# The third product of the weight tiles moves to second place in two more projection rounds

## The chip, the cores and the metric

The kernel runs on one core of a Trainium2 chip. The metric is the device time of one launch in microseconds. The kernel before takes 2483.19 us, the median of three runs that lie between 2482.68 and 2483.34.

## What is computed

Two transformer blocks, one behind the other, on 256 tokens of width 2048, in float32. What the change touches are the projections into heads:

```python
h = rmsnorm(x, norm_attn[l])
proj = h @ w_in[l]                                    # first block
qa, ka, va, qb, kb, vb = jnp.split(proj, splits, axis=-1)
ya = dilated_attention(rope(qa), rope(ka), va)        # kind A
yb = diff_attention(rope(qb), rope(kb), vb, lam)      # kind B
x = x + jnp.concatenate([ya, yb], axis=-1) @ w_out[l]
...
rq, rk, rv, rg, mq, mk, mv, g_ret, g_moba = jnp.split(h @ w_in_2[l], split_at, axis=-1)
o_ret = retention(rotary(rq), rotary(rk), rv)         # kind R
o_moba = moba_attention(rotary(mq), rotary(mk), mv)   # kind M
```

Behind each projection stands a feed-forward layer, and the other large products are of the same kind: 256 tokens times a weight matrix.

## The kernel before

**Tiles and steps.** Every weight matrix is cut into tiles of 512 rows by 512 columns (1 MB). The program is a list of 576 steps, and a step multiplies one tile. For float32 accuracy a tile is split in two: ScalarE (ACT) writes the high part w_hi (L1377), VectorE (DVE) then writes the rest, w_lo = w_raw - w_hi (L1906), and TensorE (PE) adds three products, high by high (L855), low by high (L857) and high by low (L859), for each of four chunks of 128 rows. A full step does this for both halves of the tokens: 24 matmuls. A half step does it for 128 rows of tokens or of their sums: 12 matmuls.

**Buffers and queues.** A raw tile lands by DMA in one of four slots (w_raw), and w_hi and w_lo have four buffers each. ACT and DVE split the tile of step t+3 while PE is at step t. Each engine works its own list in order. SP issues the loads in a fixed order; each load waits until the slot's last tile has been split, or, where that tile was only needed for a sum, until the sum is made. PE waits for w_lo of a step before its first matmul. ACT waits, before it writes a w_hi buffer, for the step that read it last.

**Rounds.** The heads are projected in eight rounds of kinds A, A, B, B, R, R, M, M. Rounds 1, 2, 6 and 7 project keys and queries together with a scheme that saves one product of eight (7 half steps and 4 full ones, a *unit*), and then the values with four full steps v0 to v3. In the unit P1, P2 and P3 multiply a tile as it was loaded; P4, P5, P6 and P7 multiply a difference of tiles, which DVE makes in place in w_raw first (L1881); G2, G3 (keys) and U2, U3 (queries) are full steps. P1 and P7 and P6 accumulate in one bank of misc; the results of the keys lie in one pair of banks of acc, those of the queries and P3 and P5 in the other.

The tile of P5 is made from the tiles of P1 and another, that of P6 from that of P5 and the tile of P3, that of P7 from the tile of P3 and another. DVE makes the sums of P5 and P6 ahead of the w_lo of the step before them, that of P7 ahead of the w_lo two steps before (`two_ahead`).

**The order in a unit** is written by hand, in two versions:

```python
ORDER_PAIR = "P1 G2 P5 U2 P3 P6 U3 P7 G3 P2 P4".split()
ORDER_PAIR_P3 = "P1 P3 P5 G2 P6 G3 P7 U2 U3 P2 P4".split()
P3_ROUNDS = (1, 7)
```

`pair_order` gives the second to the rounds of `P3_ROUNDS`. `plan_weights` derives the order of the loads and their slots from it, `plan_pairs` the pairs of banks, `attention_steps` and `rope_step` the steps behind which pieces of attention of the round before and the rotation of the queries run.

**Beside the steps.** The attention of a round is cut into pieces that hang on the steps of the stage behind it. Round 1's hang on D0 to D3, the four steps of the output projection that stand between rounds 1 and 2: there DVE does the softmax work (L2135, L2175, L2181) and adds the result of the step to x (L2027), both ahead of the split of the next tile. Round 5's (retention) hang on round 5's own steps and on three steps of round 6: behind the first ACT computes a gate, behind the second DVE normalises the result ret_o (L2104, L2112), and behind the third PE turns it with eight transposes (L900). PE waits there until ret_o is normalised.

Results of a unit are read by ACT and DVE (L1380 copies, L1940 and L1959 on DVE) into k_stage and qk_stage.

Of the kernel before, what the change touches and what calls it, by code (L numbers as in the profile page):

```python
# [68 lines left out]

UNIT_ROUNDS = (1, 2, 4, 5, 6, 7)  # L70
UNIT_MERGES = (0, 1, 2, 3)
P3_ROUNDS = (1, 7)
P5_FIRST = (("round", 2), ("round", 5))

def pair_order(stage):
    return ORDER_PAIR_P3 if stage[0] == "round" and stage[1] in P3_ROUNDS else ORDER_PAIR

# [102 lines left out]
def rope_step(r, j):  # L180

    if r in UNIT_ROUNDS and KIND[r] != "R":
        return STEP[("round", r), ("U3" if r in P3_ROUNDS else "P7", "P4")[j]]
    if (r, j) == (4, 1):
# [3 lines left out]
def attention_steps():  # L188

    def early(r, n):  # L190

        t0 = ROUND_T[r]
        if r not in UNIT_ROUNDS or KIND[r] == "R":
            return [t0 + k for k in range(n)]
        names = ("P3", "P6", "G3", "U2", "P2", "v0", "v1") if r in P3_ROUNDS else ("G2", "P3", "U3", "G3", "v0", "v1", "v2")
        return [STEP[("round", r), name] for name in names][:n]
# [2420 lines left out]
```

## Time and profile before

| | |
|---|---|
| median of 3 runs | 2483.19 us |
| the profiled execution | 2482.84 us, span 2481.0 us |
| PE busy | 2463.4 us, 99% of the span |
| DVE busy | 2105.0 us, 85% |
| ACT busy | 1518.1 us, 61% |
| mean granted TensorE clock | 0.999 of full speed |

A PE that is busy in 99% of the span leaves 18 us without a matmul. Round 2 runs from 181.1 us to 249.3 us of the span, round 6 from 1283.4 us to 1349.1 us. Starts of matmuls tell more than their durations: they are pipelined, so that one lasts 0.39 us while the next starts after 0.23 us. DVE's instructions overlap a little too: w_lo lasts 2.29 us, and the next one starts 2.20 us behind its start.

### The profile page before, as it was taken

Reading aid. Unit: us, or ns where it says so; the run is one execution under the profiler, and the core shown is the slowest. Engines: PE = TensorE matmul, PEld = TensorE weight load, DVE = VectorE, ACT = ScalarE, POOL = GpSimd, SP = SyncE. Lnnn points to the kernel's source line nnn. Section 1 sums busy time; section 2 is a strip of 40 time slices with the busy share of each in tenths; the row PEclk is TensorE's granted clock in tenths of the full one; section 3 lists DMA queues with packets and bytes.
Section 4 is the critical chain, followed back from the end, with each engine's and each line's share of the span. In section 5 each row is a group of like instructions: output and inputs, shape, how many; then the busy total and the mean of one; then the engine's idle time right before and its main releaser. Section 6 shows DMA issues by size and latency. Waiting matters only on the chain.

```text
span 2481.0 us, 28409 instructions
## 1 busy us (share of the span) xinstructions
PE 2463.4 (99%) x11260; PEld 2040.6 (82%) x11260; DVE 2105.0 (85%) x1717; ACT 1518.1 (61%) x1442; POOL 101.8 (4%) x95
## 2 busy tenths in 40 slices
PE   8999999999999999999999999999999999999998
PEld 7888888888888888888888888888888888888887
DVE  6878667899999999879688787877799999999997
ACT  6645555566666666665565565444566667766666
POOL 0000000000000000000000000000000000000000
PEclk9999999999999999999999999999999999999999
DMA  8546446677777777775455556557557777777775
GB/s 305 177 163 204 152 153 207 210 236 237 237 237 237 236 236 239 212 249 189 168 172 184 187 197 219 174 173 241 173 195 239 230 230 231 231 231 230 230 248 159
DMA packets 262580, 524.57 MB, mean 211 GB/s; under 512 B 9088, under 2 KB 9216, under 8 KB 262192
## 3 DMA queue, kind: packets, MB, share of 16 engines
q1 hardware_dynamic: 238688, 474.51, 55.9%
q0 software_dynamic: 22752, 46.55, 10.3%
q8 instruction: 90, 1.47, 0.2%
q10 hardware_dynamic: 1008, 1.68, 0.2%
q14 instruction: 42, 0.34, 0.0%
HBM read 478.67 MB, written 2.10 MB: 194 GB/s over the span
## 4 chain that ended last, share of the span: by engine, by line
PE 97%; DMA 1%; DVE 1%; ACT 0%; SPq 0%; issue 0%; ACTq 0%; DVEq 0%
PE acc L855 23%; PE acc L859 23%; PE acc L857 23%; PE misc L855 6%; PE misc L859 6%; PE misc L857 6%; PE acc L868 1%; PE acc L872 1%; PE acc L870 1%; PE misc L900 1%; DMA w_raw<-in_w_in 1%; PE misc L908 1%; PE misc L868 1%; PE misc L872 1%; PE misc L870 1%; PE misc L991 0%
## 5 line engine op out<-in xcount | busy, mean ns | idle before, releaser
L1906 DVE TENSOR_TENSOR w_lo<-w_raw,w_hi 128x2048 fp32r<-128x2048 f32 x475 | 1065.6, 2254 | 157.0 <-ACT w_hi L1377 155.6
L1377 ACT ACTIVATE w_hi<-w_raw 128x2048 fp32r<-128x2048 f32 x475 | 896.1, 1890 | 337.7 <-PE acc L859 234.5
L855 PE MATMUL acc<-w_hi,xt_hi 128*128 128x512 f32 x1132 | 447.1, 395 | 0.5 <-DVE w_lo L1906 0.4
L859 PE MATMUL acc<-w_hi,xt_lo 128*128 128x512 f32 x1132 | 441.3, 390 | 0.0
L857 PE MATMUL acc<-w_lo,xt_hi 128*128 128x512 f32 x1132 | 440.6, 389 | 0.0
L855 PEld LDWEIGHTS acc<-w_hi,xt_hi 128*128 128x128 f32 x1132 | 212.6, 188 | 45.0 <-issue 1.3
L859 PEld LDWEIGHTS acc<-w_hi,xt_lo 128*128 128x128 f32 x1132 | 212.4, 188 | 44.9
L857 PEld LDWEIGHTS acc<-w_lo,xt_hi 128*128 128x128 f32 x1132 | 212.7, 188 | 42.6
L1906 DVE TENSOR_TENSOR w_lo<-w_raw_more,w_hi 128x2048 fp32r<-128x2048 f32 (+1 forms) x99 | 222.2, 2244 | 29.8 <-ACT w_hi L1377 29.8
L1377 ACT ACTIVATE w_hi<-w_raw_more 128x2048 fp32r<-128x2048 f32 (+1 forms) x99 | 186.4, 1885 | 58.4 <-DVE w_raw_more L1877 15.8
L1881 DVE TENSOR_TENSOR w_raw<-w_raw 128x2048 f32<-128x2048 f32 x80 | 182.9, 2286 | 0.1
L855 PE MATMUL misc<-w_hi,xt_hi 128*128 128x512 f32 x452 | 178.7, 395 | 0.0
L859 PE MATMUL misc<-w_hi,xt_lo 128*128 128x512 f32 x452 | 176.3, 390 | 0.0
L857 PE MATMUL misc<-w_lo,xt_hi 128*128 128x512 f32 x452 | 176.0, 389 | 0.0
L1380 ACT ACTIVATE staged<-acc 128x1024 f32<-128x1024 f32 x80 | 82.4, 1030 | 116.0 <-PE acc L859 116.0
L855 PE MATMUL acc<-w_hi,h_hi 128*128 128x512 f32 x320 | 126.1, 394 | 0.0
L859 PE MATMUL acc<-w_hi,h_lo 128*128 128x512 f32 x320 | 124.9, 390 | 0.0
L857 PE MATMUL acc<-w_lo,h_hi 128*128 128x512 f32 x320 | 124.6, 389 | 0.0
L855 PE MATMUL acc<-w_hi,ht_hi 128*128 128x512 f32 x320 | 124.6, 389 | 0.0
L857 PE MATMUL acc<-w_lo,ht_hi 128*128 128x512 f32 x320 | 124.5, 389 | 0.0
L859 PE MATMUL acc<-w_hi,ht_lo 128*128 128x512 f32 x320 | 124.5, 389 | 0.0
L830 POOL DMA_DIRECT2D x<-staged x40 | 47.6, 1191 | 1290.1 <-ACT staged L1380 1276.0
(386 smaller groups left out, 4180.8 us busy)
## 6 DMA issues: line engine op xcount, KB each, us to landing
w_raw<-in_w_in SPq DMA_DIRECT2D x135, 1024.0 KB, 5.1
w_raw<-in_w_ffn_up SPq DMA_DIRECT2D x61, 1024.0 KB, 6.1
w_raw<-in_w_ffn_down SPq DMA_DIRECT2D x42, 1024.0 KB, 5.8
x<-staged POOLq DMA_DIRECT2D x80, 512.0 KB, 6.4
w_raw<-in_w_out SPq DMA_DIRECT2D x32, 1024.0 KB, 5.2
w_raw<-in_w_gate SPq DMA_DIRECT2D x32, 1024.0 KB, 6.6
w_raw<-in_w_down SPq DMA_DIRECT2D x32, 1024.0 KB, 7.0
w_raw<-in_w_up SPq DMA_DIRECT2D x27, 1024.0 KB, 5.2
```

The source lines that it names most:

```text
L830: pool.dma_start(x[:, :, n * N:(n + 1) * N], staged[k][:], accum_op=ALU.add).then_inc(staged_added[k], 16)
L855: nc.tensor.matmul(bank, hi[:, j, :], w_hi[:, t % RING, j, :], start=first and j == 0, stop=False, skip_group_check=shared)
L857: nc.tensor.matmul(bank, hi[:, j, :], w_lo[:, t % RING, j, :], start=False, stop=False, skip_group_check=shared)
L859: end = nc.tensor.matmul(bank, lo[:, j, :], w_hi[:, t % RING, j, :], start=False, stop=last and j == C - 1, skip_group_check=shared)
L868: nc.tensor.matmul(bank, hi[:, j, :], w_hi[:, t % RING, j0 + j, :], start=new and j == 0, stop=False, skip_group_check=True)
L870: nc.tensor.matmul(bank, hi[:, j, :], w_lo[:, t % RING, j0 + j, :], start=False, stop=False, skip_group_check=True)
L872: end = nc.tensor.matmul(bank, lo[:, j, :], w_hi[:, t % RING, j0 + j, :], start=False, stop=True, skip_group_check=True)
L900: end = nc.tensor.transpose(misc[:, banks[j // 2], (j % 2) * S + tok * P:(j % 2) * S + (tok + 1) * P], src[:, tok, j * P:(j + 1) * P], ide ...
L1377: nc.scalar.activation(w_hi[:, t % RING, rows], raw_tile(steps[t].slot)[:, rows], ACT.Copy).then_inc(hi_ready, 1)
L1380: return nc.scalar.activation(dst, src, func, scale=scale, **kw)
L1881: nc.vector.tensor_tensor(mine, other, mine, ALU.subtract).then_inc(sum_ready, 1)
L1906: nc.vector.tensor_tensor(w_lo[:, t % RING, rows], raw_tile(steps[t].slot)[:, rows], w_hi[:, t % RING, rows].bitcast(F32), ALU.subtract).t ...
```

## The change

Rounds 2 and 6 take the second order: P3 stands second, the three half steps P1, P3 and P5 come ahead of the first full step, and G3 moves ahead of U2 and U3.

```diff
-P3_ROUNDS = (1, 7)
+P3_ROUNDS = (1, 2, 6, 7)
```

What follows from the table. The loads of a unit come as P1's tile, P3's, P5's second one, G2, G3, U2, U3, P2's (before: P1's, G2, P5's second one, U2, P3's, U3, G3, P2's). The pairs of banks are swapped in both rounds and in all stages between them. The rotation of the queries hangs on U3, which is now last of the steps that they need (before: P7). The three pieces of round 5's attention in round 6 hang on P3, P6 and G3 (before: G2, P3 and U3). The number of instructions stays the same on each engine.

DVE around the start of round 2, from the addition of D3's result to x on; before:

```order
L2027 TENSOR_TENSOR x<-acc,x 128x2x512
L1906 TENSOR_TENSOR w_lo<-w_raw,w_hi 128x2048 x2
L1881 TENSOR_TENSOR w_raw<-w_raw 128x2048
L1906 TENSOR_TENSOR w_lo<-w_raw,w_hi 128x2048
L1881 TENSOR_TENSOR w_raw<-w_raw 128x2048
L1906 TENSOR_TENSOR w_lo<-w_raw,w_hi 128x2048 x3
```

The same place now:

```order
L2027 TENSOR_TENSOR x<-acc,x 128x2x512
L1906 TENSOR_TENSOR w_lo<-w_raw,w_hi 128x2048
L1881 TENSOR_TENSOR w_raw<-w_raw 128x2048
L1906 TENSOR_TENSOR w_lo<-w_raw,w_hi 128x2048
L1881 TENSOR_TENSOR w_raw<-w_raw 128x2048
L1906 TENSOR_TENSOR w_lo<-w_raw,w_hi 128x2048 x3
```

Before, the two w_lo behind the addition are P5's and U2's, then come the sum of P6, the w_lo of P3, the sum of P7, and the w_lo of P6, U3 and P7. Now they are: w_lo of P5, sum of P6, w_lo of G2, sum of P7, and the w_lo of P6, G3 and P7. The w_lo of the second step (G2 before, P3 now) stands ahead of these rows in both. The sums have moved up by one w_lo.

DVE in round 6, from the variance of the retention heads to the normalisation of ret_o; before:

```order
L2100 TENSOR_SCALAR head_var<-head_sumsq 128x4
L1906 TENSOR_TENSOR w_lo<-w_raw,w_hi 128x2048
L1881 TENSOR_TENSOR w_raw<-w_raw 128x2048
L1906 TENSOR_TENSOR w_lo<-w_raw,w_hi 128x2048
L1881 TENSOR_TENSOR w_raw<-w_raw 128x2048
L1906 TENSOR_TENSOR w_lo<-w_raw,w_hi 128x2048 x3
L2104 RECIPROCAL head_rstd<-head_sd 128x4
L2112 SCALAR_TENSOR_TENSOR ret_o<-ret_o,head_rstd,ret_gate 128x256 x4
```

The same place now:

```order
L2100 TENSOR_SCALAR head_var<-head_sumsq 128x4
L1881 TENSOR_TENSOR w_raw<-w_raw 128x2048
L1906 TENSOR_TENSOR w_lo<-w_raw,w_hi 128x2048
L1881 TENSOR_TENSOR w_raw<-w_raw 128x2048
L1906 TENSOR_TENSOR w_lo<-w_raw,w_hi 128x2048 x3
L1940 SCALAR_TENSOR_TENSOR qk_stage_92<-misc,rstd,qk_stage_92 128x512
L1906 TENSOR_TENSOR w_lo<-w_raw,w_hi 128x2048
L2104 RECIPROCAL head_rstd<-head_sd 128x4
L2112 SCALAR_TENSOR_TENSOR ret_o<-ret_o,head_rstd,ret_gate 128x256 x4
```

The rows are now: sum of P6, w_lo of G2, sum of P7, w_lo of P6, G3 and P7, the addition of P6's result to qk_stage, w_lo of U2, and then the normalisation. The normalisation now stands behind that addition and one more w_lo (before, it stood ahead of the addition). PE's eight transposes of ret_o follow it behind G3, the sixth step of the unit, where they stood behind U3, the seventh.

## Rows read from the trace of the kernel before

**Rows 1.** The page: busy time, the chain that ended last, DMA issues

```profile
PE 2463.4 (99%) x11260; PEld 2040.6 (82%) x11260; DVE 2105.0 (85%) x1717; ACT 1518.1 (61%) x1442; POOL 101.8 (4%) x95
...
PE 97%; DMA 1%; DVE 1%; ACT 0%; SPq 0%; issue 0%; ACTq 0%; DVEq 0%
...
w_raw<-in_w_in SPq DMA_DIRECT2D x135, 1024.0 KB, 5.1
...
w_raw<-in_w_gate SPq DMA_DIRECT2D x32, 1024.0 KB, 6.6
```

**Rows 2.** The waits of PE: us in total, times, longest us

```profile
PE acc L1160 <- DMA ident<-in_ident: 9.1, 1, 9.1
PE acc L855 <- DVE w_lo L1906: 0.4, 1, 0.4
```

**Rows 3.** Timeline of PE behind that wait: start us, us, what

```profile
46.33 0.50 PE L855 MATMUL acc<-w_hi,xt_hi 128*128 128x512 f32 x1 [0.39 <-DVE w_lo L1906]
46.67 0.40 PE L857 MATMUL acc<-w_lo,xt_hi 128*128 128x512 f32 x1
```

**Rows 4.** Timeline of PE, round 2: first matmuls of G2, P5, U2, v0

```profile
184.02 0.39 PE L855 MATMUL acc<-w_hi,xt_hi 128*128 128x512 f32 x1
...
189.46 0.39 PE L855 MATMUL acc<-w_hi,sa_hi 128*128 128x512 f32 x1
...
192.18 0.39 PE L855 MATMUL acc<-w_hi,xt_hi 128*128 128x512 f32 x1
...
222.10 0.39 PE L855 MATMUL acc<-w_hi,xt_hi 128*128 128x512 f32 x1
```

**Rows 5.** Timeline of DVE from the end of D2 into round 2

```profile
178.83 2.29 DVE L1906 TENSOR_TENSOR w_lo<-w_raw,w_hi 128x2048 fp32r<-128x2048 f32 x1
...
184.90 0.42 DVE L1914 TENSOR_TENSOR yt_lo<-misc,yt_hi 128x256 fp32r<-128x256 f32 x1 [1.24 <-ACT yt_hi L1380]
...
186.37 4.49 DVE L1906 TENSOR_TENSOR w_lo<-w_raw,w_hi 128x2048 fp32r<-128x2048 f32 x2
190.77 2.29 DVE L1881 TENSOR_TENSOR w_raw<-w_raw 128x2048 f32<-128x2048 f32 x1
```

**Rows 6.** Timelines of SP, ACT and DVE, round 2: load and split of G3

```profile
197.49 0.37 SPq L788 DMA_DIRECT2D w_raw<-in_w_in  x1
...
202.52 1.93 ACT L1377 ACTIVATE w_hi<-w_raw 128x2048 fp32r<-128x2048 f32 x1 [2.05 <-DMA w_raw<-in_w_in]
...
204.65 2.29 DVE L1906 TENSOR_TENSOR w_lo<-w_raw,w_hi 128x2048 fp32r<-128x2048 f32 x1
```

**Rows 7.** Timeline of PE, round 6: G2, U3, and the transposes behind U3

```profile
1286.33 0.39 PE L855 MATMUL acc<-w_hi,xt_hi 128*128 128x512 f32 x1
...
1305.37 0.39 PE L855 MATMUL acc<-w_hi,xt_hi 128*128 128x512 f32 x1
...
1310.82 1.03 PE L900 MATMUL misc<-ident,ret_o 128*128 128x128 f32 x8
```

**Rows 8.** Timeline of DVE, round 6: variance, normalisation of ret_o, addition of P6

```profile
1286.11 0.16 DVE L2100 TENSOR_SCALAR head_var<-head_sumsq 128x4 f32<-128x4 f32 x1
...
1304.35 0.17 DVE L2104 RECIPROCAL head_rstd<-head_sd 128x4 f32<-128x4 f32 x1
1304.56 1.67 DVE L2112 SCALAR_TENSOR_TENSOR ret_o<-ret_o,head_rstd,ret_gate 128x256 f32<-128x256 f32 x4
1306.15 0.74 DVE L1940 SCALAR_TENSOR_TENSOR qk_stage<-misc,rstd,qk_stage 128x512 f32<-128x512 f32 x1
```

**Rows 9.** Timeline of ACT, round 6: the copy of P5's result

```profile
1295.21 0.67 ACT L1380 ACTIVATE qk_stage<-acc,rstd 128x512 f32<-128x512 f32 x1
```

**Rows 10.** PE's first products, and the windows (granted clock behind POOL) of round 2

```profile
13.00 0.63 PE L846 MATMUL acc<-w_hi,xt_lo 128*128 128x512 f32 x1
13.43 0.63 PE L844 MATMUL acc<-w_hi,xt_hi 128*128 128x512 f32 x1
...
181.00:222.10 41.10, 41.10 (x184) 34.01 (x182) 39.31 (x36) 25.20 (x20) 0.00 (x0) 1.00 0.66 219
```

## The prediction

> **What bounds the kernel now.** I read the busy times and the chain that ended last first, then who PE waits for, then the two changed places on the timelines. PE is busy in 99% of the span and holds 97% of the chain [rows 1]. The list of its waits has two lines: 9.1 us at the start, before any product, and 0.4 us once for a low part w_lo [rows 2], at 46 us, far ahead of round 2 [rows 3]. So in rounds 2 and 6 PE runs without a wait. In round 2 its starts confirm it: a full step takes 5.44 us (184.02 to 189.46), a half step 2.72 us (189.46 to 192.18), and from the second step to v0 lie 38.08 us, which is 4 x 5.44 + 6 x 2.72 exactly [rows 4]. The same matmuls stand there afterwards. A new order can therefore win nothing in these two rounds; what is left to ask is whether DVE, whose low parts PE waits for, still arrives in time. Half steps are the tight ones: PE needs 2.72 us for one, while DVE needs 2.20 us for its w_lo and another 2.20 us for its difference of tiles (from 186.37 two w_lo start 2.20 us apart, and the next instruction stands at 190.77, all back to back [rows 5]).
>
> **Round 2, second step.** Up to the low part of the second step DVE's list is the same, so P3's is ready when G2's was, at 178.83 + 2.29 = 181.12 [rows 5], and P3 starts at 184.02 as G2 did [rows 4]. No wait.
>
> **Round 2, P5.** P3 is a half step, so PE is at P5 at 184.02 + 2.72 = 186.74; before, with G2 in between, it was there at 189.46 [rows 4]. P5's low part cannot move forward: it stands behind attention and the addition of D3, all of which hang on PE's pieces ahead of the unit, and ends at 186.37 + 2.29 = 188.66 [rows 5]. Before, that was 0.80 us early; now PE starts about 0.04 us behind it, at 188.70, a wait of 1.96 us. On resuming, the first matmul takes 0.34 us to the next one (46.33 to 46.67 [rows 3]) in place of 5.44 / 24 = 0.23, another 0.11 us. P5 ends at 188.70 + 2.72 + 0.11 = 191.53.
>
> **Round 2, G2.** DVE now makes the sum of P6 ahead of G2's low part: sum from 188.57, low part from 190.77 to 193.06 (the slots of the two instructions that stand there before [rows 5]). PE starts at 193.10: a wait of 1.57 us and 0.11 us to resume. G2 ends at 193.10 + 5.44 + 0.11 = 198.65.
>
> **Round 2, P6 and G3.** DVE goes on with the sum of P7 (192.97) and P6's low part (195.17 to 197.46); P6 does not wait and ends at 201.37. G3's tile now needs the slot that G2's tile leaves, so its load is issued at 193.08, when G2's low part is done. From issue to the start of w_hi on an idle ACT took 5.03 us (197.49 to 202.52), w_hi 1.93 us, and w_lo 2.29 us [rows 6]; the median landing of w_in tiles is 5.1 us [rows 1]. I take 5.05 us and 0.1 us between high and low part (at most 0.20, from 204.45 to 204.65 [rows 6], where DVE had other work too). G3's low part ends at 193.08 + 5.05 + 1.93 + 0.1 + 2.29 = 202.45, PE starts at 202.50: a wait of 1.13 us and 0.11 us. A tile that lands as late as the 6.6 us of w_gate [rows 1] would add 1.55 us; one that never bites would take 1.24 us off.
>
> **Round 2, the rest.** From there on DVE gets ahead: P7's low part ends about 204.7 against PE at 208.1, U2's about 207.6 against 210.8, and two full steps follow. The reading of both query banks now stands behind U3 (about 221.7), done by 223.1, and v0, which writes one of these pairs, is due at 227.1: 4 us of cover. Swapped pairs and slots, copies by ACT and the order of loads cost nothing by themselves; the banks that G2 needs are free once D3's result is added, which DVE does ahead of P5's low part. Sum of the round: 1.96 + 1.57 + 1.13 + 3 x 0.11 = **4.99 us**.
>
> **Round 6, products.** Here DVE is further ahead, and P5 does not wait. The sum of P6 follows the variance, which ends at 1286.27 [rows 8]; G2's low part then ends at 1290.7, while PE is there at 1286.33 + 2 x 2.72 = 1291.77 [rows 7]. G3's load, issued at 1290.7, gives a high part at 1297.7 and a low part at 1300.1 by the same durations; PE is due at 1299.93: 0.2 us.
>
> **Round 6, the transposes.** Behind G3 PE now turns ret_o. Without a wait it is there after P3, P5, G2, P6 and G3, 3 x 2.72 + 2 x 5.44 = 19.04 us behind 1286.33, at 1305.37, where U3 starts before [rows 7]. Before, it turned ret_o at 1310.82 [rows 7], 4.6 us behind its normalisation (1304.56 + 1.67 = 1306.23 [rows 8]). Now ACT copies P5's result (0.67 us [rows 9]) and splits P7's tile until 1300.2; DVE's low part of P7 ends at 1302.6, the addition of P6 takes about 0.7 us [rows 8], U2's low part ends at 1305.4, and reciprocal and normalisation take 1.88 us (1304.35 to 1306.23 [rows 8]): ret_o is ready at 1307.2. PE waits **1.8 us**, in which the 0.2 us of G3 is contained. Everything behind it (U2's low part long there, two full steps) has cover.
>
> **The sum.** 4.99 + 1.8 = 6.8 us. The profiled execution took 2482.84 us, so it would take 2489.6; it lies 0.35 us under the median of the runs shown, which would become 2490.0. Nothing gives this back: PE has no later wait of any size [rows 2] that the delay could fill.
>
> **Rivals.**
> - *The transposes find ret_o ready* (B). Its chain has six links, and 1.8 us are gone if DVE and ACT run that much ahead of my sum. Then 4.99 us remain: 2488.2.
> - *G3 in round 2 is covered too* (E), if its load lands about 1.2 us faster than the row: 4.99 - 1.24 = 3.8, hence 2487.0. Against it: the row shows an undisturbed load.
> - *Later loads* (F): 6.6 us in both rounds: 6.8 + 2 x 1.55 = 9.9, hence 2493.1. For it: G3's and U2's loads are issued 2 us apart now.
> - *The clock* (C). PE now stops three times within 16 us. At the start, after 9.1 us of idling [rows 2], matmuls came every 0.43 us (13.00 to 13.43 [rows 10]), about twice the 0.23 us of the full 2.4 GHz, as at the lower level of 1.2 GHz. If all from 9.1 to 13.43 ran so, half of 4.3 us was lost; by that estimate a fall costs 2.2 us, and one to three of them give 2492.2 to 2496.6. Against it: after the wait at 46 us the first matmul took 0.34 us and not 0.43 [rows 3]; the granted clock of round 2 is 1.00 now [rows 10]. [...]
> - *Not slower* (D). If DVE came to P5's low part 3.6 us earlier (G2's low part would then end at 189.46, when PE is there), all three waits of round 2 are gone and only round 6's remain: 2485.0, within 0.2%. The place is DVE's idling ahead of 184.90; it is 1.24 us long [rows 5], too short by 2.4 us.
> - *That the order does not arrive on the engines* is excluded: DVE's rows under the change show both sums moved up.
>
> **How the numbers follow.** Forecast 66%, B 10%, E 6%, F 8%, C 5%, D 4%, faster 1% (nothing in PE's waits is there to be won). The likeliest is 2490.0. The range 2488.0 to 2492.7 holds the forecast, B, and the smaller half of F and C; E, D and the rest, some 17%, lie outside. About 0.2%, 5.0 us, is what a measurement can tell from no change; B lies on that line, so same is D + E + half of B, 15%, slower 84%.
>
> **What would show it.** In the changed profile PE should wait for w_lo at P5 (2.0 us), G2 (1.6) and G3 (1.1) of round 2, near 187, 192 and 201 us, and for DVE's ret_o near 1310 us (5 us later than in the sum above), 1.8 us; v0 of round 2 should start at 227.1 and not 222.10. Its list of waits should be some 6.5 us longer. It is wrong if P5 starts within 0.5 us of P3's end, if PE waits in steps I did not name, or if the matmuls behind the waits come every 0.43 us.

## The result, and the profile after

The changed kernel takes 2489.83 us (median of 9 runs, 2489.16 to 2490.06) against 2482.68 us before (9 runs, 2482.15 to 2483.43): 7.15 us more, a ratio of 1.0028 with a 95% interval of 1.0019 to 1.0037. Forecast were 2490.0 us, 2488.0 to 2492.7. The profiled execution of the changed kernel has a span of 2488.1 us, 7.1 us above the 2481.0 us of before.

The page of the changed kernel, busy times and the chain that ended last, to be laid beside [rows 1]:

```profile
PE 2465.8 (99%) x11260; PEld 2040.5 (82%) x11260; DVE 2105.0 (85%) x1717; ACT 1518.2 (61%) x1442; POOL 101.8 (4%) x95
...
PE 96%; DVE 2%; DMA 1%; ACT 1%; issue 0%; SPq 0%; DVEq 0%; ACTq 0%
```

DVE and ACT do the same work in the same time. PE has the same 11260 matmuls, but is busy 2.4 us longer, most of it in the slow matmuls shown below. DVE's share of the chain has grown from 1% to 2%. Who PE waits for (us in total, times, longest us), beside [rows 2]:

```profile
PE acc L1160 <- DMA ident<-in_ident: 9.2, 1, 9.2
PE acc L855 <- DVE w_lo L1906: 3.8, 5, 1.9
PE misc L900 <- DVE ret_o L2112: 1.2, 1, 1.2
```

The list is 4.7 us longer than before and not 6.5 us. Of its five waits for w_lo two lie in round 2, 1.91 us at P5 and 1.03 us at G3. The other three are of 0.2 to 0.5 us and stand outside rounds 2 and 6, at 40.08, 46.34 and 1455.63 us (the last is on no list of before, but the start there is only 0.05 us later against the matmul ahead of it, 0.54 in place of 0.49 us). One of the three waits of round 2 that were forecast is missing, that at G2. The timeline of PE shows what stands in its place (start us, us, what; round 2 of the changed kernel, beside [rows 4]):

```profile
184.03 0.39 PE L855 MATMUL acc<-w_hi,sa_hi 128*128 128x512 f32 x1
...
188.81 0.47 PE L855 MATMUL acc<-w_hi,sa_hi 128*128 128x512 f32 x1 [1.91 <-DVE w_lo L1906]
...
189.62 0.63 PE L855 MATMUL acc<-w_hi,sa_hi 128*128 128x512 f32 x1
190.05 0.63 PE L857 MATMUL acc<-w_lo,sa_hi 128*128 128x512 f32 x1
...
192.61 0.54 PE L857 MATMUL acc<-w_lo,sa_hi 128*128 128x512 f32 x1
...
193.23 0.45 PE L855 MATMUL acc<-w_hi,xt_hi 128*128 128x512 f32 x1
...
202.69 0.50 PE L855 MATMUL acc<-w_hi,xt_hi 128*128 128x512 f32 x1 [1.03 <-DVE w_lo L1906]
...
227.33 0.39 PE L855 MATMUL acc<-w_hi,xt_hi 128*128 128x512 f32 x1
```

P3 starts at 184.03 without a wait, P5 at 188.81 behind 1.91 us of waiting. Then its matmuls come 0.43 us apart (189.62 to 190.05), which is twice the 0.23 us that they take elsewhere. The windows of the same stretch give the granted clock (the figure behind POOL):

```profile
186.70:188.80 2.10, 0.21 (x1) 0.02 (x1) 2.10 (x2) 0.56 (x1) 0.00 (x0) 1.00 0.00 0
188.80:193.20 4.40, 4.39 (x12) 3.31 (x13) 4.40 (x3) 1.91 (x1) 0.00 (x0) 0.61 0.00 0
193.20:199.00 5.80, 5.80 (x26) 4.79 (x26) 4.27 (x2) 1.36 (x2) 0.00 (x0) 1.00 0.85 288
```

The clock was at half, 1.2 GHz, from 189.51 to 192.93 us (3.41 us), which is the 0.61 of the middle window: (4.40 - 3.41 / 2) / 4.40. PE stood still in the window ahead and worked without a gap in this one. P5, a step of 2.72 us, took 4.42 us, to 193.23. What DVE did meanwhile, beside [rows 5]:

```profile
186.38 2.28 DVE L1906 TENSOR_TENSOR w_lo<-w_raw,w_hi 128x2048 fp32r<-128x2048 f32 x1
188.58 2.28 DVE L1881 TENSOR_TENSOR w_raw<-w_raw 128x2048 f32<-128x2048 f32 x1
190.78 2.28 DVE L1906 TENSOR_TENSOR w_lo<-w_raw,w_hi 128x2048 fp32r<-128x2048 f32 x1
...
200.34 4.49 DVE L1906 TENSOR_TENSOR w_lo<-w_raw,w_hi 128x2048 fp32r<-128x2048 f32 x2 [2.87 <-ACT w_hi L1377]
```

G2's low part ended at 190.78 + 2.28 = 193.06. PE had started P5 0.15 us behind the end of its low part (188.81 against 186.38 + 2.28 = 188.66), so G2 could not have started before about 193.2 in any case; the slow matmuls of P5 filled the time in which PE would have waited for it, and cost next to nothing beyond that. The tile of G3, beside [rows 6], on SP and ACT:

```profile
193.09 2.57 SPq L788 DMA_DIRECT2D w_raw<-in_w_in  x2
```

```profile
198.33 3.72 ACT L1377 ACTIVATE w_hi<-w_raw 128x2048 fp32r<-128x2048 f32 x2 [4.20 <-DMA w_raw<-in_w_in]
```

Its load goes out the moment that G2's low part is done, the high part starts 5.24 us later, and DVE's low part stands behind it (the 2.87 us above, put down to ACT's w_hi).

Round 6, beside [rows 7] and [rows 8]. PE at G3 and at the transposes of ret_o, then DVE's normalisation:

```profile
1305.42 0.50 PE L855 MATMUL acc<-w_hi,xt_hi 128*128 128x512 f32 x1
...
1312.38 1.09 PE L900 MATMUL misc<-ident,ret_o 128*128 128x128 f32 x8 [1.22 <-DVE ret_o L2112]
```

```profile
1310.66 1.67 DVE L2112 SCALAR_TENSOR_TENSOR ret_o<-ret_o,head_rstd,ret_gate 128x256 f32<-128x256 f32 x4
```

The normalisation ends at 1312.33 and PE turns its result from 1312.38. G3's delay is no wait of the list, as it is too short: P3 starts at 1291.56, G3 is due 13.60 us later, at 1305.16, and starts 0.26 us behind that. All of the rest of the kernel stands 7.1 us later than before, with no further difference.

**How late each step is.** A step's lateness is its start less the start of the second step (which is P3 here and never waits), less the 2.72 or 5.44 us of each step in between. It is the sum of all waits, slow restarts and slow matmuls up to there, in one number:

| round 2, us late at the start of | P5 | G2 | P6 | G3 | U2 |
|---|---|---|---|---|---|
| forecast | 1.96 | 3.64 | 3.75 | 4.88 | 4.99 |
| the changed kernel | 2.06 | 3.76 | 3.87 | 5.06 | 5.22 |

Round 6 adds 1.86 us: v0 of round 2 stands 5.23 us later than before, v0 of round 6 7.08 us.

### The profile page after: what moved, and what is told of

It is laid out like the page before. It is cut to its first block, busy times and chain, and to the rows that moved or that the text cites. A ratio compares the mean times of both kernels' runs of the same rounds, so it can differ in the third digit from the quotient of the medians.

```text
span 2488.1 us, 28407 instructions
## 1 busy us (share of the span) xinstructions
PE 2465.8 (99%) x11260; PEld 2040.5 (82%) x11260; DVE 2105.0 (85%) x1717; ACT 1518.2 (61%) x1442; POOL 101.8 (4%) x95
## 4 chain that ended last, share of the span: by engine, by line
PE 96%; DVE 2%; DMA 1%; ACT 1%; issue 0%; SPq 0%; DVEq 0%; ACTq 0%
PE acc L855 22%; PE acc L859 22%; PE acc L857 22%; PE misc L855 6%; PE misc L859 6%; PE misc L857 6%; PE acc L872 1%; PE acc L868 1%; PE acc L870 1%; PE misc L900 1%; DMA w_raw<-in_w_in 1%; PE misc L908 1%; PE misc L868 1%; PE misc L872 1%; PE misc L870 1%; DVE w_lo L1906 1%
```

## The experiments

Each is timed beside the kernel before, whose median was 2482.61 us beside round 2 alone, round 6 alone, the sum of P6 behind and the turning behind P7, and 2482.47 us beside the other four.

| | median us (range, runs) | against before | ratio, 95% interval |
|---|---|---|---|
| round 2 alone | 2488.08 (2487.21 to 2488.95, 11) | +5.47 | 1.0021, 1.0012 to 1.0030 |
| round 6 alone | 2484.60 (2483.73 to 2485.16, 11) | +1.99 | 1.0007, 0.9998 to 1.0016 |
| round 2, sum of P6 behind | 2485.76 (2485.19 to 2487.16, 11) | +3.15 | 1.0013, 1.0004 to 1.0022 |
| round 2, split early | 2488.64 (2487.88 to 2490.36, 9) | +6.17 | 1.0026, 1.0016 to 1.0035 |
| round 2, both moves | 2485.97 (2485.22 to 2487.14, 11) | +3.50 | 1.0014, 1.0005 to 1.0023 |
| round 6, turning behind P7 | 2482.75 (2482.44 to 2483.40, 11) | +0.14 | 1.0000, 0.9991 to 1.0009 |
| before, P5's low part twice | 2484.63 (2484.07 to 2485.74, 11) | +2.16 | 1.0008, 0.9999 to 1.0017 |
| before, P5's low part three times | 2489.04 (2487.97 to 2490.76, 7) | +6.57 | 1.0027, 1.0016 to 1.0038 |

The lateness of the steps in the profiles of those that change round 2:

| us late at the start of | P5 | G2 | P6 | G3 | U2 |
|---|---|---|---|---|---|
| round 2 alone | 2.06 | 3.75 | 3.84 | 4.84 | 4.97 |
| sum of P6 behind | 2.06 | 2.18 | 2.70 | 2.83 | 2.84 |
| split early | 0.00 | 3.75 | 5.47 | 5.47 | 5.47 |
| both moves | 0.00 | 1.96 | 3.13 | 3.22 | 3.28 |

### Each round alone

```diff
-P3_ROUNDS = (1, 2, 6, 7)
+P3_ROUNDS = (1, 2, 7)
```

> Round 2 alone takes the new order. If the two rounds cost what their own waits say, v0 of round 2 starts 5.2 us later than before (227.33 against 222.10 in the changed kernel) and nothing gives it back: 5.2 us over the kernel before. If instead the swapped pairs of banks and slots between the rounds cost time, more or less than 5.2 us, and round 6 alone does not make up the rest to 7.1 us.

```diff
-P3_ROUNDS = (1, 2, 6, 7)
+P3_ROUNDS = (1, 6, 7)
```

> Round 6 alone takes the new order. If the costs are those of the rounds' own waits: 1.9 us over the kernel before (0.4 us at G3, 1.4 us at the transposes), and PE waits once for ret_o, 1.2 us by the list of waits. If round 6's waits came from the delay of round 2 or from the swapped slots: no wait for ret_o and no difference.

Round 2 alone costs 5.47 us, round 6 alone 1.99 us (its interval just includes no change, so this size rests on its profile as well). Together that is 7.46 us, against 7.15 us for both at once; the difference is smaller than the ranges of the runs. In the profile of round 2 alone PE's clock did not fall. P5, then G2, on the timeline of PE:

```profile
188.19 0.47 PE L855 MATMUL acc<-w_hi,sa_hi 128*128 128x512 f32 x1 [1.90 <-DVE w_lo L1906]
...
192.60 0.47 PE L855 MATMUL acc<-w_hi,xt_hi 128*128 128x512 f32 x1 [1.40 <-DVE w_lo L1906]
```

and the window over P5's matmuls:

```profile
188.10:192.50 4.40, 3.01 (x12) 2.17 (x12) 4.40 (x3) 2.22 (x2) 0.00 (x0) 1.00 0.01 2
```

The granted clock is 1.00, PE is busy for 3.0 of 4.4 us, and the wait at G2 is there, 1.40 us long. In the changed kernel the same 12 matmuls filled the stretch at half clock. G2 is 3.75 us late here and 3.76 us there: whether the clock falls behind P5 makes no difference to G2's start, because DVE's low part sets it. The 0.25 us that lie between the two at U2 (4.97 and 5.22) come from G3's load, which took 5.01 us to the start of the high part here (192.48 to 197.49) and 5.24 us there.

Of round 6 alone the list of PE's waits has, beside the one at the start, these two:

```profile
PE misc L900 <- DVE ret_o L2112: 1.2, 1, 1.2
PE acc L855 <- DVE w_lo L1906: 0.2, 1, 0.2
```

The first is the wait at the transposes that was forecast. The second is not G3's: it stands at 1450.25 us, outside round 6. PE at G3, at the transposes and there:

```profile
1300.08 0.50 PE L855 MATMUL acc<-w_hi,xt_hi 128*128 128x512 f32 x1
...
1307.05 1.09 PE L900 MATMUL misc<-ident,ret_o 128*128 128x128 f32 x8 [1.23 <-DVE ret_o L2112]
...
1450.25 0.50 PE L855 MATMUL acc<-w_hi,xt_hi 128*128 128x512 f32 x1 [0.15 <-DVE w_lo L1906]
```

G3 is 0.14 us late without a listed wait (0.26 us in the changed kernel). Up to v0 round 6 adds 1.75 us here and 1.86 us there, so its cost does not come from the delay of round 2.

### Round 2 with the sum of P6 behind G2's low part

The first of the two moves takes away what the prediction gave as the cause of G2's wait: DVE makes the difference of tiles for P6 behind the low part of G2, where before the change it also stood behind a low part of a full step.

```diff
         def behind(t):
-            return t in UNIT_STEP and sums[t].name == "P4"
+            return t in UNIT_STEP and (sums[t].name == "P4" or UNIT_STEP[t] == (("round", 2), "P6"))
```

> As the new order in round 2 alone, but DVE makes the sum of P6 behind G2's low part, so that this is ready 2.2 us earlier, near 190.9 us. Theory A (G2 waits for its low part): G2 follows P5 at 191.6, G3 waits about 0.6 us, in all 2.9 us over the kernel before. Theory B (after its wait P5 runs at half the clock until 192.9, and that alone would hold G2 until 193.2): G2 still starts near 193.2, G3 does not wait any more, in all about 3.9 us over the kernel before, and the granted clock shows a stretch of 3.4 us at 0.5.

It is 2.3 us faster than round 2 alone. P5 is as late as ever, and G2 follows it without a wait, at 191.79. P6 now waits:

```profile
191.79 0.39 PE L855 MATMUL acc<-w_hi,xt_hi 128*128 128x512 f32 x1
...
197.75 0.47 PE L855 MATMUL misc<-w_hi,sa_hi 128*128 128x512 f32 x1 [0.37 <-DVE w_lo L1906]
```

The clock did not fall in this profile and not in that of round 2 alone, so the two differ by the place of the sum: standing ahead of G2's low part, it was the cause of G2's wait. Theory B needs a fall behind P5 and is not tried by this profile. It also held back G3: here the load of G3 goes out at 191.03, as G2's low part is done earlier, and G3 has no wait of its own (2.83 us late against P6's 2.70). The price is 0.37 us and the restart at P6, whose low part now comes behind two sums in a row; the expectation had a wait of 0.6 us at G3 instead.

### Round 2 with DVE's split ahead of the pieces of attention

P5's wait came, by the prediction, from attention and the addition of D3 standing ahead of P5's low part. This move lets DVE split P5's tile ahead of them.

```diff
             pair_of_columns(t, front=True)
-            if softmax_step(t):
+            late = not softmax_step(t) or t == DOWN_T[0] + 3
+            if not late:
                 pieces(t)
             split(t + LEAD)
-            if not softmax_step(t):
+            if late:
                 pieces(t)
```

> As the new order in round 2 alone, but at D3 DVE splits P5's tile ahead of the attention and the addition to x, so that P5's low part is ready near 183.4 us and P5 cannot wait. The work of DVE is the same, so G2's low part still ends near 193.1 us. Theory A (the end is set by the last late low part, G2's): PE waits 3.6 us at G2 in place of 2.0 at P5, and the time stays 5.2 us over the kernel before (5.0 to 5.3; more, up to 6.9, if the clock falls behind the longer wait and nothing hides it). Rival (each wait has its own price): 2.1 us less, 3.1 us over the kernel before.

P5 does not wait any more (its matmul at 186.47 is in step with the one before it), and the kernel is not faster for it, with 6.17 us against 5.47 us. G2 waits for all of it. PE behind P5, with the window over G2's first matmuls:

```profile
186.47 0.39 PE L855 MATMUL acc<-w_hi,sa_hi 128*128 128x512 f32 x1
...
192.94 0.58 PE L855 MATMUL acc<-w_hi,xt_hi 128*128 128x512 f32 x1 [3.58 <-DVE w_lo L1906]
193.32 0.63 PE L857 MATMUL acc<-w_lo,xt_hi 128*128 128x512 f32 x1
193.75 0.63 PE L859 MATMUL acc<-w_hi,xt_lo 128*128 128x512 f32 x1
```

```profile
192.90:196.60 3.70, 3.66 (x9) 2.91 (x10) 3.70 (x2) 0.21 (x1) 0.00 (x0) 0.54 0.68 223
```

G2 is 3.75 us late, exactly as in round 2 alone. What DVE has to do before G2's low part is the same in sum, whichever of it stands first: the two waits at P5 and G2 are one delay, which shows at G2 alone if P5 is served first. Of the two expectations the one that carries all of it over to G2 holds, and the one in which P5's part is won (3.1 us) falls. Here the clock fell behind the wait, with the matmuls 0.43 us apart, and nothing hid it at P6: G2's lateness of 3.75 us has grown to 5.47 us there, by 1.72 us with the restart. In exchange G3 found its low part ready, so at U2 only 0.50 us of that is left (5.47 against 4.97 us in round 2 alone).

### Both moves together

```diff
-            return t in UNIT_STEP and sums[t].name == "P4"
+            return t in UNIT_STEP and (sums[t].name == "P4" or UNIT_STEP[t] == (("round", 2), "P6"))
...
+            late = not softmax_step(t) or t == DOWN_T[0] + 3
```

> Both moves at once in round 2: P5's tile is split ahead of the attention at D3, and the sum of P6 is made behind G2's low part, which then ends near 190.9 us while PE is at G2 at 189.46. Queue theory: one wait of 1.4 us at G2, then G3's tile lands near 196.1, its low part ends near 200.4 and PE waits another 1.2 us there; 2.8 us over the kernel before. If the clock falls behind the first wait: G2 runs up to 1.7 us longer, which takes the place of G3's wait, 3.2 us over the kernel before.

The rest of the edit is that of the run above. The kernel is 3.50 us slower than before. PE's waits for low parts:

```profile
PE acc L855 <- DVE w_lo L1906: 2.2, 3, 1.8
PE misc L855 <- DVE w_lo L1906: 0.9, 1, 0.9
```

The wait at G2 was foreseen with 1.4 us and is 1.8 us long, since DVE stands still for 0.32 us ahead of G2's low part, until ACT's high part is there (its w_lo starts at 188.93 us). The second wait was expected at G3 and came at P6 (0.9 us), as with the sum behind alone: what DVE does up to P6's low part is again the same work in sum, two sums, three low parts, attention and the addition, and P6 is 3.13 us late here, with the 0.32 us, and 2.70 us there. With these two moves, then, some 3 us of round 2's 5 are left: they are DVE's work up to P6's low part, and neither of these two orders of it gets rid of them.

### Round 6 with the turning of ret_o behind P7

```diff
-    steps[5] = [STEP[("round", 5), name] for name in ("U3", "G3", "P4")] + early(6, 3)
+    steps[5] = [STEP[("round", 5), name] for name in ("U3", "G3", "P4")] + early(6, 2) + [STEP[("round", 6), "P7"]]
```

It starts from the kernel with round 6 alone and hangs the third piece, the transposes, on the next step.

> As the new order in round 6 alone, but the transposes of ret_o and what belongs to them hang on P7, one half step later than G3. If ret_o's place in DVE's queue is what PE waits for, 2.7 us more are enough for the 1.4 us that it was late: no wait for ret_o, G3's 0.4 us remain, 0.4 us over the kernel before. If the transposes cost time for another reason (the banks, ACT's copies behind them), 1.9 us as with G3.

The kernel's time can't be told from that of before (+0.14 us). The list of PE's waits has one line, that of the start, and the transposes come without a wait, behind a ret_o that has been ready since 1304.84 + 1.67 = 1306.51. PE at G3, P7 and the transposes, then DVE:

```profile
1299.60 0.50 PE L855 MATMUL acc<-w_hi,xt_hi 128*128 128x512 f32 x1
...
1305.17 0.39 PE L855 MATMUL misc<-w_hi,sa_hi 128*128 128x512 f32 x1
...
1307.90 1.03 PE L900 MATMUL misc<-ident,ret_o 128*128 128x128 f32 x8
```

```profile
1304.84 1.67 DVE L2112 SCALAR_TENSOR_TENSOR ret_o<-ret_o,head_rstd,ret_gate 128x256 f32<-128x256 f32 x4
```

This settles most of round 6: of the 1.75 us that it costs alone 1.46 were the place of the transposes, one half step too early. The rest is still on the timeline: P3 starts at 1285.84, so G3 is 0.16 us late, and with its slow restart P7 is 0.29 us late, where 0.4 us were expected. Up to v0 nothing is added to that. It does not show in the time, since the start of an execution differs by more: the second step of round 6 starts 0.49 us earlier here than in [rows 7].

### The kernel before with a longer way to P5's low part

To see what a wait of PE costs by itself, the low part of P5 in round 2 is written once or twice more than needed in the kernel before. Nothing else is changed; the spare writes give the same values.

```diff
+            for _ in range(1 if t == STEP[("round", 2), "P5"] else 0):
+                link(nc.vector.tensor_tensor(w_lo[:, t % RING, rows], raw_tile(steps[t].slot)[:, rows],
+                                             w_hi[:, t % RING, rows].bitcast(F32), ALU.subtract))
```

> The order of the kernel before, but DVE writes P5's low part in round 2 twice, one after the other, so that it is ready 2.35 us later, near 191.0 us, and PE, due at 189.46, waits 1.6 us for it; the next low part still comes in time. If a wait of this length costs only itself: 1.7 us over the kernel before. If the clock falls behind it as behind P5's wait of 1.9 us in the changed kernel: up to 1.7 us more, 3.4 us, and a stretch of 3.4 us at 0.5 in the granted clock.

```diff
+            for _ in range(2 if t == STEP[("round", 2), "P5"] else 0):
```

> The same with three writes of P5's low part: ready near 193.4 us, PE waits 3.9 us once. If a wait costs only itself: 4.1 us over the kernel before. If the clock falls behind it, with nothing late behind P5 to hide it: 5.8 us, with P5's matmuls 0.43 us apart.

With one more write P5 waits 1.51 us, and the granted clock behind it stays at 1.00 (the interval of this kernel's time just includes no change, so its price rests on the profile):

```profile
190.60 0.47 PE L855 MATMUL acc<-w_hi,sa_hi 128*128 128x512 f32 x1 [1.51 <-DVE w_lo L1909]
```

```profile
190.60:194.00 3.40, 3.40 (x15) 2.81 (x16) 3.40 (x2) 0.35 (x1) 0.00 (x0) 1.00 0.16 14
```

With two more it waits 3.83 us, and the clock falls, 1.4 us after the matmuls came back:

```profile
194.32 0.47 PE L855 MATMUL acc<-w_hi,sa_hi 128*128 128x512 f32 x1 [3.83 <-DVE w_lo L1909]
...
195.80 0.63 PE L855 MATMUL acc<-w_hi,sa_hi 128*128 128x512 f32 x1
196.22 0.63 PE L857 MATMUL acc<-w_lo,sa_hi 128*128 128x512 f32 x1
```

```profile
195.70:199.20 3.50, 3.50 (x11) 2.69 (x9) 3.50 (x3) 0.60 (x2) 0.00 (x0) 0.51 0.43 119
```

P5 is 3.99 us late there, and the step behind the next 5.70 us: the fall costs 1.7 us, with the restart, where no other wait lies in its way. The prices expected without a fall (1.7 and 4.1 us) fit the lateness at P5 (1.67 and 3.99 us); the second kernel as a whole is above both of its expectations (4.1 and 5.8 us), at 6.57 us. Part of that has nothing to do with round 2: in this profile the second step of round 2 starts at 184.89, 0.87 us later than in [rows 4]. 0.87 + 5.70 = 6.57 us, and its span is 6.6 us above that of before.

## Why the prediction was right, step by step

**The bound.** It held. PE had no wait to lose in rounds 2 and 6, so the new order could only cost. No variant that was run is faster than the kernel before, and the one in which only G3 is late, by 0.16 us, can't be told from it.

**P5, 1.96 + 0.11 us.** Right: 1.91 us of waiting, 2.06 us late. The low part stands where DVE's list put it; the 0.10 us more are PE's start 0.15 us behind its end, where the prediction took 0.04 us from the wait at 46 us.

**G2, 1.57 + 0.11 us.** Right in its amount (3.76 us late against 3.64) and in its cause, which the run with the sum behind shows. In the profiled execution it did not appear as a wait, because P5's half-clock matmuls took its place. In round 2 alone it did, with 1.40 us. The prediction said that it would be wrong if matmuls behind the waits came every 0.43 us. They did, and the time was right nevertheless: this sign was badly chosen, since a slow step ahead of a tile that is late anyway costs next to nothing. That the fall came just there was luck and not foreseen: behind P5 in the kernel before with two more writes a fall cost 1.7 us.

**G3, 1.13 + 0.11 us.** Right: 1.03 us of waiting, 5.06 us late against 4.88. The load goes out at 193.09 as forecast (193.08), the high part starts 5.24 us later where 5.05 us were taken, and the low part follows without delay. Rival E, a covered load, is out, and so is F, a load of 6.6 us.

**Round 6, 1.8 us.** Right as a whole (1.86 us), a little differently divided: 0.26 us and the restart at G3, and then 1.22 us in place of 1.8 us less G3's share. ret_o was ready at 1312.33, which is 1307.1 without the 5.23 us that round 2 cost; 1307.2 was forecast. Rival B is out. The run with the turning behind P7 shows that all but some 0.3 us of round 6's cost hung on the place of the transposes.

**The clock (rival C).** It was the part that was furthest off, in three ways. The rival with its time of 2492.2 us and more had 5% and did not come, but the fall itself did, in the profile of the changed kernel. Its price was estimated as 2.2 us from the start of the kernel, but the falls measured 1.6 to 1.7 us: about half of the 3.41 us that each of them lasted. And the rival added it to the waits, while the fall here lay inside the next one. The Trainium skill (TensorE: Matmul & The Clock Gate, section HAM oscillation) describes a kernel that is throttled anew after each of its waits for a DMA, and puts the loss at half of the throttled time. The traces agree with the half, 1.6 to 1.7 of 3.41 us. A fall after each wait they don't show: of the waits of 1.9 us in round 2 one was followed by a fall in its profile and two were not.

**Rival D.** Its mechanism, DVE coming earlier to P5's low part, was tried in the run with the split early. Only P5's wait went, and G2 was as late as without it, since all of the work ahead of G2's low part still stood there. The rival would need DVE to be done with that work earlier, and no run here does that.

**What stays open.** The profiled execution of the changed kernel adds up to its span: 5.23 + 1.86 = 7.09 us against 7.1 us. The medians of most experiments lie further up than the lateness in their profiles: before with two more writes 6.57 against 5.70 us, split early 6.17 against 5.47 us, round 2 alone 5.47 against 4.97 us, and four others by 0.2 to 0.3 us. The start differs from execution to execution (in these eight profiles of round 2 the second step starts between 183.41 and 184.89 us, and in the two earliest PE did not wait at 46 us as it did in [rows 3]). Falls of the clock also seem to come in some executions of a kernel and not in others. For each execution the mean granted clock is on record, rounded to 0.999 or 0.998: the lower value stands in 7 of 9 executions of split early, 5 of 7 of two more writes, 4 of 11 of the sum behind (all four among the five longest), 2 of 9 of the changed kernel, 2 of 11 of both moves and 1 of 11 of round 2 alone. It stands in none of the 33 of the three kernels whose waits in rounds 2 and 6 are all of 1.5 us or less and in none of the 60 of the kernel before that were timed beside the experiments. This is a sign and no count of falls, since the clock is also low at the end of each profiled execution: the profile of split early, which has a fall, reads 0.999. How much of each median comes from the start and how much from falls can't be told.

## What to carry to other kernels

Where an engine has no waits, a new order of its work can bring nothing, and its cost is found on the engine that feeds it: lay the consumer's due times (here 2.72 us for a half step) beside the feeder's list in its new order, with every instruction that stands ahead. Add the feeder's work up to each due time and see by how much it is late there; a wait that is taken away comes back at the next step, unless the feeder's work ahead of that step gets smaller too. A piece that hangs on a step by its number moves with the order, so ask for each such piece whether its input is still early enough; here one step later took 1.46 of round 6's 1.75 us away.

## What the runs showed of the hardware

In three profiles PE's granted clock fell to half, 1.2 GHz, behind single waits that stood between long stretches of full work, and stayed there for 3.41 us each time, although PE worked through them without a gap. The fall came 0.2 to 1.4 us after the matmuls were back, so a wait's neighbour on the timeline may look undisturbed. Behind which waits it came:

| wait of PE | granted clock behind it |
|---|---|
| 3.83 us (before, two more writes) | 0.5 for 3.41 us |
| 3.58 us (round 2, split early) | 0.5 for 3.41 us |
| 1.91 us (the changed kernel, P5) | 0.5 for 3.41 us |
| 1.90 us (round 2 alone, P5) | 1.00 |
| 1.90 us (sum of P6 behind, P5) | 1.00 |
| 1.8 us (both moves, G2) | 1.00 |
| 1.51 us (before, one more write) | 1.00 |
| 1.40 us (round 2 alone, G2) | 1.00 |
| 1.22 us (the changed kernel, transposes) | 1.00 |

Waits of 1.90 and 1.91 us at the same place had different results, and the mean clocks of the other executions point to falls in some executions of one kernel and not in others. So the length of the wait alone hardly decides; what else does, these runs don't tell.
